# Splitting every fourth weight load of three token tiles into two loads of unequal partition counts

## What was changed

From piece 49 on, every fourth piece whose tile is 1, 2 or 3 is loaded by two DMAs in place of one. The first takes the upper 120 (tile 1), 104 (tile 2) or 88 (tile 3) partitions, the second the remaining 8, 24 or 40. By the order of the pieces there are 8 split pieces of tile 1, 11 of tile 2 and 10 of tile 3. Both loads raise the same semaphore by 16, and TensorE waits for the sum. The bytes, their places and what each piece waits for stay as they were.

```diff
 PLACES = [(n - LENT_END) % (UV_RING if n < LENT_END else W_RING) for n in range(len(PIECES))]
+
+CUT = [{1: 120, 2: 104, 3: 88}[PIECES[n][0]] if n >= LENT_END and n % 4 == 0 and PIECES[n][0] else P
+       for n in range(len(PIECES))]
+LOADS = [1 + (c < P) for c in CUT]
...
                 if BEFORE[n] is not None:
                     piece_read(sp, BEFORE[n])
-                sp.dma_start(place_of(n), w[tile // NT, PIECE_ROWS.index((unit, half))]).then_inc(w_in[PLACES[n]], 16)
+                for rows in (slice(0, CUT[n]), slice(CUT[n], P))[:LOADS[n]]:
+                    sp.dma_start(place_of(n)[rows, :], w[tile // NT, PIECE_ROWS.index((unit, half)), rows, :]
+                                 ).then_inc(w_in[PLACES[n]], 16)
...
-                pe.wait_ge(w_in[PLACES[n]], 16 * (PLACES[:n].count(PLACES[n]) + 1))
+                pe.wait_ge(w_in[PLACES[n]], 16 * sum(LOADS[m] for m in range(n + 1) if PLACES[m] == PLACES[n]))
```

## The program it belongs to

```python
def token_mixer(x, w_in, w_moba_out, w_ret_out, w_out):
    q_a, k_a, v_a, q_r, k_r, v_r, g_r, gate_a, gate_r = split(einsum('bsd,de->bse', x, w_in))
    y_a = moba_attention(rope(q_a), rope(k_a), v_a)               # 8 heads of 64
    y_r = silu(g_r) * group_norm(retention(rot(q_r), rot(k_r), v_r))  # 4 heads, 128 / 256
    merged = sigmoid(gate_a) * (y_a @ w_moba_out) + sigmoid(gate_r) * (y_r @ w_ret_out)
    return merged @ w_out

def peer_ffn(x, w_query, sub_keys, expert_u, expert_v):
    q = (x @ w_query).reshape(L, 8, 2, 128)
    s = einsum('lhpd,pkd->lhpk', q, sub_keys)                     # 2 x 128 keys for each head
    fin_s, fin_i = top 16 of the 16 x 16 sums of the two top 16   # of 16384 experts
    h = gelu(einsum('ld,lhkd->lhk', x, expert_u[fin_i]))
    return einsum('lhk,lhkd->ld', softmax(fin_s) * h, expert_v[fin_i])

for l in range(2):
    x = layer_norm(ALPHA * x + token_mixer(x, ...), ln1_g[l], ln1_b[l])
    x = layer_norm(ALPHA * x + peer_ffn(x, ...), ln2_g[l], ln2_b[l])
```

## Baseline

| | |
|---|---|
| median of 3 runs | 1811.03 us (1810.77 to 1813.62) |
| time of the profiled execution | 1813.08 us |
| its span | 1811.3 us |
| PE busy | 1591.9 us (88%) |
| DVE busy | 1199.4 us (66%) |
| POOL busy | 575.2 us (32%) |
| ACT busy | 288.2 us (16%) |
| moved by DMA | 728.35 MB, mean 402 GB/s |

### Profiler output for the unedited kernel

One profiled execution on the slowest core, in us unless ns is written; L12 is line 12 of the kernel. 1 busy time (PEld: TensorE's weight loads), 2 busy tenths in 40 slices (PEclk: granted clock), 3 DMA queues, 4 the chain that ended last, 5 costly groups with the idle time before them and its releaser, 6 DMA issues.

```text
span 1811.3 us, 19144 instructions
## 1 busy us (share of the span) xinstructions
PE 1591.9 (88%) x6124; PEld 912.1 (50%) x6124; DVE 1199.4 (66%) x3235; ACT 288.2 (16%) x907; POOL 575.2 (32%) x516
## 2 busy tenths in 40 slices
PE   8999989988898899899978889799997787889776
PEld 3595545755454444467634444357654343434332
DVE  0214687756677766866686786678567777777765
ACT  0100121111112110211111111121111211111111
POOL 0000344323244322322224332232323443444441
PEclk9999989989899999999989899899998998999998
DMA  9888999999999999999999999999999999999995
GB/s 397 340 305 282 408 393 422 420 420 421 421 403 421 421 421 421 422 421 420 421 409 409 407 413 422 421 400 421 421 421 410 408 416 390 421 420 412 422 415 227
DMA packets 101412, 728.35 MB, mean 402 GB/s; under 512 B 11264, under 2 KB 11712, under 8 KB 13120
## 3 DMA queue, kind: packets, MB, share of 16 engines
q0 software_dynamic: 73728, 536.90, 72.0%
q1 hardware_dynamic: 25920, 185.87, 25.4%
q10 hardware_dynamic: 1664, 4.37, 0.6%
HBM read 726.05 MB, written 1.05 MB: 401 GB/s over the span
## 4 chain that ended last, share of the span: by engine, by line
DMA 47%; PE 32%; DVE 13%; issue 4%; ACT 2%; DVEq 1%; POOL 1%; POOLq 0%; ACTq 0%
DMA uv_sb<-in_peer_uv,ints 47%; PE banks L600 13%; PE banks L408 10%; DVE uv_sb L1075 6%; PE banks L419 4%; PE banks L566 2%; DVE banks L1108 2%; DVEq L824 1%; ACT diag_sb L765 1%; PE banks L532 1%; ACT small L755 1%; POOL uv_sb L379 1%; DVE x_sb L992 1%; DVE small L1096 1%; DVE small L1091 1%
## 5 line engine op out<-in xcount | busy, mean ns | idle before, releaser
L600 PE MATMUL banks<-uv_sb,diag_sb 128*128 128x512 f32 x1792 | 864.6, 638 | 173.9 <-ACT diag_sb L765 173.7
L379 POOL DMA_INDIRECT uv_sb<-in_peer_uv,ints x512 | 575.0, 1123 | 1207.7 <-PE banks L600 616.7
L1075 DVE CUSTOM_DVE_ANT_0 uv_sb<-uv_sb,x_sb 128x1024 f32<-128x1024 f32 x512 | 612.7, 1223 | 304.9 <-DMA uv_sb<-in_peer_uv,ints 294.0
L600 PEld LDWEIGHTS banks<-uv_sb,diag_sb 128*128 128x128 f32 x1792 | 356.5, 204 | 634.1 <-issue 419.5
L755 ACT ACTIVATE small<-small 128x4 f32<-128x4 f32 (+2 forms) x131 | 27.0, 206 | 1117.5 <-DVE small L1091 1117.5
L408 PE MATMUL banks<-w_ring,xT_sb 128*128 128x512 f32 x416 | 182.9, 593 | 0.0
L765 ACT ACTIVATE diag_sb<-const_sb,small 128x128 f32<-128x128 f32 x448 | 145.2, 391 | 30.2 <-DVE small L1096 29.5
L408 PEld LDWEIGHTS banks<-w_ring,xT_sb 128*128 128x128 f32 x416 | 77.8, 190 | 91.8 <-issue 91.8
L566 PEld LDWEIGHTS banks<-x1T_sb,w_ring 128*128 128x128 f32 x992 | 115.3, 192 | 13.9 <-issue 12.9
L566 PE MATMUL banks<-x1T_sb,w_ring 128*128 128x128 f32 x992 | 115.9, 275 | 0.7 <-ACT x1T_sb L634 0.7
L419 PEld LDWEIGHTS banks<-xT_sb,w_ring 128*128 128x128 f32 x832 | 94.6, 192 | 2.1 <-issue 1.9
(11 more groups left out here) (131 smaller groups left out, 1045.3 us busy)
## 6 DMA issues: line engine op xcount, KB each, us to landing
w_ring<-in_w SPq DMA_DIRECT2D x143, 1024.0 KB, 10.3
uv_sb<-in_w SPq DMA_DIRECT2D x33, 1024.0 KB, 7.0
uv_sb<-in_peer_uv,ints POOLq DMA_INDIRECT x512, 17.0
const_sb<-in_consts ACTq DMA_DIRECT2D x1, 1096.0 KB, 9.9
x_sb<-in_x ACTq DMA_DIRECT2D x2, 512.0 KB, 16.6
pg_sb<-in_norms ACTq DMA_DIRECT2D x2, 512.0 KB, 5.5
xT_sb<-in_x_T ACTq DMA_DIRECT2D x3, 256.0 KB, 5.9
out<-x_sb SPq DMA_DIRECT2D x1, 512.0 KB, 12.9
```

What stands on the lines that cost most here:

```text
L379: pool.indirect_dma_start(uv_rows[:, n % UV_RING, :], None, uv_flat, bass.IndirectOffsetOnAxis(ap=idx[h % 3][:, j:j + 1], axis=0)).then_in ...
L600: last = pe.matmul(acc[:, hf, :], diags[:, ROW_NO[n] % DIAGS, :], uv_rows[:, n % UV_RING, D + hf * BLK:D + (hf + 1) * BLK], start=False, s ...
L1075: dve.tensor_tensor_reduce(out=row, in0=row, in1=xs[:, head // PH % NT, :], scale=1.0, scalar=0.0, op0=ALU.mult, op1=ALU.add, accum_out=hd ...
```

## Expected

Transfers were taken to bound the kernel from about 170 to 1490 us. Uneven rows on the fullest DMA engines cost 21.8 us, 3 us taken off as hidden: +19 us on 1811 us, so 1830 us, range 1818 to 1838 us.

## On the chip

Run time went up by 8.5%.

The kernel with the split loads took 1966.58 us (median of 4 runs, 1965.12 to 1967.98), against 1811.41 us before (4 runs): a ratio of 1.0854, 95% interval 1.0841 to 1.0867, so 155.2 us more. The profiled execution's span was 1964.7 us, 153.4 us longer than before, and its own time was 1966.46 us.

What follows compares the result with a forecast made beforehand.

Steps and rivals of the forecast that it cites:

- transfers bound the kernel in this stretch: From about 170 to 1490 us, DMA share 1.01 at 418 and 415 GB/s; VectorE waits 220.4 us for gathers.
- a later weight piece costs nothing by itself: TensorE's waits for weight pieces are not among the longest, so a piece landing a little later adds no time.
- 120, 104 and 88 partitions go to 15, 13 and 11 engines and the rest to 8, 12 and 10: Split loads: equal shares of whole rows, first part 8 per engine, rest 1, 2 or 4 on the first engines.
- the excess of 70 rows on the fullest engines: Engines 0 to 7 each get 8 + 22 + 40 = 70 extra rows over the split pieces, 21.8 us.
- less 3: 3 us taken off because some excess is hidden where transfers run below 421 GB/s, leaving +19 us.
- At 421 GB/s over 16 engines a row of 8 KB takes 0.311 us: Price of each excess row on the fullest DMA engines, giving 21.8 us for 70 rows.
- The bytes stay: Transfers keep their bytes; only how they are dealt to the 16 DMA engines may change.
- The rival that was named: 421 GB/s is a shared engine limit, or the rest lands on idle engines: 1811 us; within 0.2% had chance 0.11.
- The range of 1818 to 1838 us: Forecast range for the whole kernel's time, around 1830 us; slower had chance 0.87.

## Afterwards

### Why the prediction was wrong: it counted how many rows each engine gets, not where it writes them

The main cause of the 155.2 us is that the two loads of a cut piece, each of which writes a block of neighbouring partitions, take longer for each packet than a whole load of 128 partitions, and so do the gathers that run beside them. In the changed kernel packets of a cut piece took 508 ns on average where the same rows took 315 ns before, gather packets beside them 524 ns where they took 320 ns, and 141.6 of the 153.4 us of longer span are such longer packets. It is not the number of loads: with the same 29 pieces cut across the columns, two loads of 128 partitions each, the kernel took 1815.16 us against 1813.46 us before. Nor is it uneven shares: with cuts into 112 and 16 partitions, both of which divide evenly over 16 engines, it still took 1904.24 us, +90.8 us. It is where the rows are written: with two halves of 64 partitions it took 1923.6 us, and with the same reads written to even and then odd partitions 1812.98 us, as before. That last pair was run for the halves alone; that the cuts of the change lose in the same way is concluded from their packets, which grew longer in the same two groups. That engines hold each other up as they write is the reading of this, not seen itself.

- That transfers bound the kernel in this stretch: right. VectorE's wait for gathers grew from 294.0 to 454.8 us, by 160.8 us, and the span by 153.4 us.
- That a later weight piece costs nothing by itself: right. TensorE's largest groups of matmuls waited 0.9 and 1.6 us for weights. The loss reached the end through the gathers, which share the engines.
- That 120, 104 and 88 partitions go to 15, 13 and 11 engines and the rest to 8, 12 and 10: the numbers of engines are right. Queue q1 had exactly 205 more closing packets. The Trainium skill, "DMA: Bandwidth & Descriptors", the section on why a DMA increments its semaphore by 16, has this dealing by the largest divisor up to 16, and by that count the trace agrees; which engines they are, no view here shows.
- That the excess of 70 rows on the fullest engines costs 21.8 us, less 3: the kind is right, the size was smaller. Engines without a packet are 11.8 us of the span, good to about 4. With 88 and 40 partitions in all 29 pieces these were 24.7 us, where the full excess would be 29 x 4 x 0.311 = 36.
- "At 421 GB/s over 16 engines a row of 8 KB takes 0.311 us": this is the step that failed, with the premise "The bytes stay" that let nothing but the dealing change. It priced every row at the rate of a kernel in which all loads have 128 partitions, and took that rate for a property of the engine alone. With the split loads, rows took longer, in the gathers as well: q0 took 72.0% of 16 x 1811.3 us for 73728 packets, 0.283 us each with the closing ones, and then 70.6% of 16 x 1964.7 us, 0.301 us each. No term of the sum stood for that, and it was some twelve times the idle part.
- The rival that was named, a limit shared by all engines or a rest that lands on idle engines, would have given no loss at all. The alternative that mattered was on the slow side: that the same rows, written in another order or place, each take longer.
- The range of 1818 to 1838 us was narrow because it varied only how much of 22 us is hidden, and left no room for a second mechanism.

The Trainium skill has a rule that would explain why the place of the writes matters. The Trainium skill, "SBUF — State Buffer", Door 1: The DMA port swizzle, says that DMA reaches the memory through 16 ports of eight partitions each, that 0 to 63 reach only eight of them, and that the first 64 partitions therefore get half the rate of 128 in large transfers. The Trainium skill, "DMA: Bandwidth & Descriptors", The descriptor swizzle, says that in a transfer of 128 partitions each engine writes one port. By these, two halves of 64 crowd 16 engines on eight ports each time, even and odd partitions reach all 16, and a whole load never crowds. The measured +110.1 us for the halves, -0.5 us for even and odd, and +1.7 us for the cut across columns agree in direction. With the halves, packets of the cut pieces took 538 ns where they took 315 ns, 1.7 times as long, and gather packets beside them 543 ns where the others took 317 ns. No run here sees a port, so the ports remain the likeliest reading of a shown effect.

Two points stay open. The first is the dealing of rows inside a load. I had assumed that each engine takes consecutive rows, counted the rows that then go by another engine than in a whole load, and priced each at 0.039 us. That gave 128 us for 112 and 16 partitions, 72 for the halves, 127 for even and odd, and 131 + 9 for shares = 140 for 120 and 8, where 90.8, 110.1, -0.5 and 133.4 us were measured. It comes close in one of four, so the dealing is not known. The second is that 112 and 16 against 120 and 8, nearly the same partitions, differ by 42.6 us, while one more row on the fullest engines explains 9. That runs of eight rows meet more often than runs of seven is only argued.

### What to carry to other kernels

Where transfers bound a kernel as here, load all 128 partitions at once; if a load must be cut, cut it across the columns (+1.7 us for 29 cut pieces, with no change inside the interval) and not into blocks of neighbouring partitions (+91 to +182 us). A load that is off the critical path can still slow those on it. Look at GB/s beside the DMA share: here a rate that fell at a full share, with the same bytes and almost the same number of packets, meant that packets took longer, and a share that fell with it (0.99 with 88 and 40 partitions in all cut pieces) that engines stood idle. When a sum prices a changed transfer at the old rate, ask what made that rate possible.

### What the runs showed of the hardware that I had not expected

- Cutting 29 of 176 weight pieces, 29 MB of 728 MB, by partitions lowered the rate of all transfers to 373 and 361 GB/s over two stretches of 430 us and more, at a DMA share of 1.01 and 0.99.
- Two loads of 64 partitions cost nothing when each takes every second partition (-0.5 us), and 3.8 us a piece when each takes a half (110.1 / 29). A whole piece of 1 MB takes only 2.5 us at 421 GB/s.
- Gathers from another queue took 543 ns a packet of 8 KB beside such halves, and 315 ns beside the even and odd loads.
- The mean granted clock was lower where TensorE was busy for less of the span: 0.915 after and 0.913 with 88 and 40 in all pieces, both at 82%, against 0.946 before at 88% and 0.954 with even and odd at 87%.
